# Ada and the first weights in four pieces by columns, with x_lo of four tiles on VectorE

## What was changed

The first ada block comes in four pieces of 256 columns, and the first two weight blocks in four pieces of two row blocks each. TensorE sums the first ada piece directly; the others are added by VectorE in two chains a piece, summed between half tiles, and give the scale of two row blocks. TensorE runs tiles 0 and 1 piece by piece in four banks. ScalarE copies these four results to SBUF (`stage`), and `affine` reads the copies. VectorE makes x_lo of tiles 0 to 3. The shift block comes in the same way; its sums stand within tiles 2 and 3, and the sums of keys times values of the first tiles move to visits 5 to 9. Beside that, key and query loads of the first attention step are issued ahead of the table, and some other loads and stores are reordered.

```diff
-ADA_ROWS = [0, 2, 4, 6, 7, KB]
+PIECES = KB // 2
+ADDED = KB * (2 * PIECES - 1)
...
+KEYS_AT = {(5, 0): [0], (5, 1): [1], (6, 0): [2], (6, 1): [3], (7, 0): [4], (7, 1): [5], (8, 0): [6], (8, 1): [7], (9, 0): [8]}
...
+        staging = [[k_dec[:, 0], f_state[:, 0]], [k_dec[:, 1], b_state0[:]]]
...
-                return bank[(2 * v + n + 2) % 6 if v < B0 else (2 * v + n) % 3]
+                return bank[(2 * v + n + 2) % 6 if v < 3 else (2 * v + n - 5) % 6 if v < B0 else (2 * v + n) % 3]
...
-                rows = slice(ADA_ROWS[q], ADA_ROWS[q + 1])
-                at_least(sp, ada_added, KB * (n - 1) + rows.stop)
-                sp.dma_start(ada[:, rows], a["ada"][n, :, rows]).then_inc(ada_in[q], 16)
-            def load_first(b, half):
-                rows = slice(4 * half, 4 * half + 4)
-                sp.dma_start(raw_first[b][:, rows], a["w_in"][b, :, rows]).then_inc(raw_in[b][half], 16)
+                if n > 0 and q == 0:
+                    sp.wait_ge(ada_summed, 1)
+                if n > 0 and q > 0:
+                    sp.wait_ge(ada_added, KB * q)
+                sp.dma_start(ada[:, q], a["ada"][n, q]).then_inc(ada_in[q], 16)
+            def load_first(b, q):
+                rows = slice(2 * q, 2 * q + 2)
+                i, half = piece_in(b, 2 * q)
+                sp.dma_start(raw_first[b][:, rows], a["w_in"][b, :, rows]).then_inc(raw_in[i][half], 16)
             sp.dma_start(cond[:], a["c"]).then_inc(cond_in, 16)
-            for q in range(len(ada_in)):
+            for to, name in ((norm_gain, "norm_gain"), (b_cols, "b_cols")):
+                sp.dma_start(to[:], a[name]).then_inc(scale_in, 16)
+            for q in range(PIECES):
                 load_ada(0, q)
-            load_first(0, 0)
-            load_xT(0)
-            load_first(0, 1)
-            load_first(1, 0)
-            load_xT(1)
-            load_first(1, 1)
-            for q in range(3):
-                load_ada(1, q)
+                if q == 0:
+                    load_xT(0)
+                for b in range(2):
+                    load_first(b, q)
+                if q == 0:
+                    load_xT(1)
             load_xT(2)
-            for q in range(3, len(ada_in)):
-                load_ada(1, q)
-            for m in range(2):
-                load_x(m)
-                load_trig(m)
+            load_ada(1, 0)
+            load_ada(1, 1)
+            load_xT(3)
+            load_ada(1, 2)
+            load_x(0)
+            load_ada(1, 3)
+            load_x(1)
+            load_trig(0)
+            load_trig(1)
...
-                        load_table(0)
                         load_kT(0)
                         load_queries(0)
-                    if t == 2:
+                        load_table(0)
+                    if t == 5:
                         load_gate_half(0)
                         load_gate_half(1)
+                    if t == 1:
+                        load_queries(1)
+                        load_values(0)
+                        store_y1(A2 - 1)
...
-            for v in range(3):
-                low(v)
+            pool.wait_ge(lo_made, 4)
             x_power(0)
             x_power(1)
-            low(3)
+            low(4)
             x_power(2)
-            low(4)
+            low(5)
             x_power(3)
             x_power(4)
-            for w in range(4, VISITS + 1):
+            for w in range(5, VISITS + 1):
...
+            def stage(v, n):
+                act.wait_ge(projected, 2 * v + n + 1)
+                nc.scalar.activation(staging[v][n], proj_bank(v, n)[:], ACT.Copy).then_inc(staged, 1)
             high(0)
-            for p in range(16):
-                split_hi(p)
-                if p == 7:
-                    high(1)
-            act.wait_ge(small_in, 96)
-            nc.scalar.activation(lg[:], lg[:], ACT.Exp).then_inc(lg_made, 1)
+            for q in range(PIECES):
+                for b in range(2):
+                    split_hi(KB * b + 2 * q)
+                    split_hi(KB * b + 2 * q + 1)
+                    if q == 0 and b == 0:
+                        high(1)
+                if q == 1:
+                    act.wait_ge(small_in, 96)
+                    nc.scalar.activation(lg[:], lg[:], ACT.Exp).then_inc(lg_made, 1)
             high(2)
+            stage(0, 0)
+            stage(0, 1)
+            high(3)
+            stage(1, 0)
+            stage(1, 1)
+            act.wait_ge(expo_made, 1)
+            nc.scalar.activation(expo[:], expo[:], ACT.Exp).then_inc(decays_made, 1)
             square_x(0)
             square_x(1)
-            act.wait_ge(expo_made, 1)
-            nc.scalar.activation(expo[:], expo[:], ACT.Exp).then_inc(decays_made, 1)
-            high(3)
+            high(4)
             take_bias(0)
             square_x(2)
-            high(4)
+            high(5)
...
+            def add_ada(n, q):
+                dve.wait_ge(ada_in[q], 16 * (n + 1))
+                dve.wait_ge(silu_made, 1)
+                acc = [t[:].rearrange("p a n -> p (a n)")[:, q * 2 * P:(q + 1) * 2 * P] for t in (y0, y1)]
+                before = KB * (PIECES * n + q - 1)
+                if n > 0:
+                    dve.wait_ge(ada_summed, q + 1)
+                for k in range(2):
+                    V.tensor_scalar(acc[k], ada[:, q, k], silu_c[:, k:k + 1], None, ALU.mult).then_inc(ada_added, 1)
+                for k in range(2, KB):
+                    dve.wait_ge(ada_added, before + k - 1)
+                    V.scalar_tensor_tensor(out=acc[k % 2], in0=ada[:, q, k], scalar=silu_c[:, k:k + 1], in1=acc[k % 2], op0=ALU.mult,
+                                           op1=ALU.add).then_inc(ada_added, 1)
+                    if n > 0 and q > 0:
+                        if k == 2:
+                            make_shift(q - 1)
+                        if k in (3, 6):
+                            shift(2 * q - 2 + k // 6)
+            def make_scale(q):
+                cols = slice(2 * q, 2 * q + 2)
+                if q == 0:
+                    dve.wait_ge(scale_in, 32)
+                dve.wait_ge(ada_summed, q + 1)
+                V.tensor_tensor(mod[:, 0, cols], bank[7][:, cols], b_cols[:, 0, cols], ALU.add).then_inc(scale_added, 1)
+                dve.wait_ge(scale_added, q + 1)
+                V.scalar_tensor_tensor(out=mod[:, 0, cols], in0=mod[:, 0, cols], scalar=1.0, in1=norm_gain[:, cols],
+                                       op0=ALU.add, op1=ALU.mult).then_inc(mod_made, 1)
+                dve.wait_ge(mod_made, q + 1)
+            def make_shift(q):
+                dve.wait_ge(ada_summed, PIECES + q + 1)
+                V.tensor_tensor(mod[:, 1, 2 * q:2 * q + 2], bank[7][:, KB + 2 * q:KB + 2 * q + 2], b_cols[:, 1, 2 * q:2 * q + 2],
+                                ALU.add).then_inc(mod_made, 1)
+                dve.wait_ge(mod_made, PIECES + q + 1)
...
-            spread_rows(0)
-            for k in range(KB):
-                add_ada(0, k)
-            spread_rows(1)
-            dve.wait_ge(scale_in, 32)
-            dve.wait_ge(ada_summed, 1)
-            V.tensor_tensor(mod[:, 0], bank[7][:, 0:KB], b_cols[:, 0], ALU.add).then_inc(scale_added, 1)
-            dve.wait_ge(scale_added, 1)
-            V.scalar_tensor_tensor(out=mod[:, 0], in0=mod[:, 0], scalar=1.0, in1=norm_gain[:], op0=ALU.add, op1=ALU.mult
-                                   ).then_inc(mod_made, 1)
-            dve.wait_ge(mod_made, 1)
-            for p in range(16):
-                split_lo(p)
             def mean_x(m):
                 s = STAT_SLOTS[m]
                 dve.wait_ge(x_squared, m + 1)
                 V.tensor_scalar(x_sum[:, s:s + 1], x_sum[:, s:s + 1], 1.0 / D, EPS, ALU.mult, ALU.add).then_inc(x_meaned, 1)
-            for k in range(KB):
-                add_ada(1, k)
-            make_exponents()
-            dve.wait_ge(ada_summed, 2)
-            V.tensor_tensor(mod[:, 1], bank[7][:, KB:2 * KB], b_cols[:, 1], ALU.add).then_inc(mod_made, 1)
-            dve.wait_ge(mod_made, 2)
-            for p in range(KB + 3):
-                shift(p)
-                if p == 3:
-                    mean_x(0)
-                    mean_x(1)
+            spread_rows(1)
+            def low(v):
+                dve.wait_ge(hi_made, v + 1)
+                at_least(dve, projected, 2 * (v - 1))
+                V.tensor_tensor(x_lo[:, v % 2], xT[:, v % 2], x_hi[:, v % 2].bitcast(F32), ALU.subtract).then_inc(lo_made, 1)
+            low(0)
+            for q in range(PIECES):
+                if q > 0:
+                    add_ada(0, q)
+                if q in (1, 2):
+                    spread_rows(0, 16 * (q - 1), 16 * q)
+                if q == PIECES - 1:
+                    make_exponents()
+                make_scale(q)
+                for b in range(2):
+                    split_lo(KB * b + 2 * q)
+                    split_lo(KB * b + 2 * q + 1)
+                    if q == 0 and b == 0:
+                        low(1)
```

(235 more changed lines are left out.)

44 lines of the change are left out of this document (12 added, 32 removed).

## The computation

```python
def encoder_layer(x, c, norm_gain, w_ada, b_ada, w_in, na_q_gain, na_k_gain, na_rpb,
                  ret_decay_f, ret_decay_b, ret_out_gain, w_out):
    B, T, _ = x.shape
    mod = jax.nn.silu(c) @ w_ada + b_ada
    shift, scale, gate = jnp.split(mod, 3, axis=-1)
    h = rms_norm(x, norm_gain) * (1 + scale[:, None]) + shift[:, None]
    proj = h @ w_in
    ...
    na = neighborhood_attention(qa, ka, to_heads(va, NA_HEADS), na_rpb)
    ...
    ret = (fwd + bwd).transpose(0, 2, 1, 3)
    ...
    mix = jnp.concatenate([na, ret], axis=-1) @ w_out
    return x + gate[:, None] * mix
```

## Where the time went without the edit

| what | value |
|---|---|
| time, median of 3 runs | 870.59 us (869.89 to 871.08) |
| the profiled execution's own time | 870.71 us |
| its span, slowest core (all cores 859.0 to 868.6) | 868.6 us |
| TensorE busy (matmuls) | 827.5 us, 95% |
| VectorE busy | 534.0 us, 61% |
| ScalarE busy | 316.1 us, 36% |
| GpSimd busy | 258.7 us, 30% |
| TensorE busy in 0:20, 20:30, 30:40, 40:50 us | 0, 3.84, 8.84, 10.00 us |
| DMA moved in 0:10, 10:20, 20:30, 30:40 us | 208, 281, 327, 331 GB/s |
| TensorE busy in 200:868 us | 658.21 us |

### Its profile

The page is one execution under the profiler, slowest core; times in us unless marked ns, Lnnn a source line. Parts: engine busy times, 40 slices in busy tenths (PEclk is TensorE's granted clock), DMA queues, the critical chain, the costliest instruction groups (busy, mean ns, idle before and its releaser), DMA issues.

```text
span 868.6 us, 12310 instructions; the slowest of 8 cores (859.0 to 868.6 us)
## 1 busy us (share of the span) xinstructions
PE 827.5 (95%) x4268; PEld 681.9 (79%) x4268; DVE 534.0 (61%) x981; ACT 316.1 (36%) x636; POOL 258.7 (30%) x179
## 2 busy tenths in 40 slices
PE   0799999999999999999999999999999999999998
PEld 0677888788888788778888888888788888888786
DVE  5896678558876487534446545544577936675742
ACT  0623433334432445334443543433245442423210
POOL 1231312245443233523444354433121131311000
PEclk9999999999999999999999999999999999999999
DMA  8961974369865776799887798762184454457432
GB/s 248 333 230 38 269 222 116 116 188 294 234 168 150 209 217 185 209 268 249 237 254 226 223 274 245 214 194 88 43 295 158 143 211 162 155 176 244 146 102 74
DMA packets 104532, 169.46 MB, mean 195 GB/s; under 512 B 30423, under 2 KB 65239, under 8 KB 100887
## 3 DMA queue, kind: packets, MB, share of 16 engines
q1 hardware_dynamic: 103184, 168.60, 64.1%
q10 hardware_dynamic: 1287, 0.08, 0.1%
HBM read 140.28 MB, written 32.29 MB: 199 GB/s over the span
## 4 chain that ended last, share of the span: by engine, by line
PE 81%; DMA 7%; DVE 5%; SPq 2%; ACT 2%; issue 2%; POOL 1%; DVEq 0%; POOLq 0%; ACTq 0%
PE bank L1646 59%; PE bank L1811 6%; PE bank L1652 3%; PE bank L1768 3%; DMA ada<-in_ada 3%; DMA xT<-in_xT 2%; PE bank L1744 2%; PE bank L1756 2%; DVE bias L1205 2%; DMA rg_in<-rg_d 1%; DMA q_step<-q_d 1%; DMA table<-table_d 1%; SPq L490 1%; PE bank L1688 1%; PE bank L1629 1%
## 5 line engine op out<-in xcount | busy, mean ns | idle before, releaser
L1646 PE MATMUL bank<-w_hi,x_hi 128*128 128x512 f32 x864 | 354.5, 410 | 5.4 <-DVE w_lo L1189 5.0
L1646 PE MATMUL bank<-w_hi,x_lo 128*128 128x512 f32 x864 | 339.8, 393 | 0.0
L1646 PE MATMUL bank<-w_lo,x_hi 128*128 128x512 f32 x864 | 339.7, 393 | 0.0
L794 POOL TENSOR_TENSOR x_lo<-xT,x_hi 128x1024 fp32r<-128x1024 f32 x54 | 129.8, 2403 | 262.9 <-ACT x_hi L888 262.9
L1646 PEld LDWEIGHTS bank<-w_hi,x_hi 128*128 128x128 f32 x864 | 164.2, 190 | 41.9 <-issue 5.2
L1646 PEld LDWEIGHTS bank<-w_hi,x_lo 128*128 128x128 f32 x864 | 163.5, 189 | 36.1
L1646 PEld LDWEIGHTS bank<-w_lo,x_hi 128*128 128x128 f32 x864 | 164.1, 190 | 32.1 <-issue 2.2
L1262 DVE SCALAR_TENSOR_TENSOR y<-bank,x_rstd,bias 128x512 f32<-128x512 f32 x96 | 71.3, 744 | 28.1 <-PE bank L1646 22.1
L888 ACT ACTIVATE x_hi<-xT 128x1024 fp32r<-128x1024 f32 x54 | 57.0, 1055 | 55.0 <-DMA xT<-in_xT 33.3
L995 ACT ACTIVATE probs<-biased,neg_max 128x480 f32<-128x480 f32 x48 | 33.3, 695 | 102.6 <-DVE neg_max L1396 102.5
L816 POOL TENSOR_TENSOR biased<-table,row_mask 128x480 f32<-128x480 f32 x48 | 50.1, 1053 | 69.1 <-ACT probs L995 43.2
(11 more groups left out here) (141 smaller groups left out, 950.7 us busy)
## 6 DMA issues: line engine op xcount, KB each, us to landing
xT<-in_xT SPq DMA_DIRECT2D x54, 512.0 KB, 4.9
x_tok<-in_x SPq DMA_DIRECT2D x32, 512.0 KB, 7.4
w_raw<-in_w_in SPq DMA_DIRECT2D x16, 1024.0 KB, 8.2
table<-table_d SPq DMA_DIRECT2D x24, 480.0 KB, 7.7
kT<-kT_d SPq DMA_DIRECT2D x12, 768.0 KB, 7.0
ada<-in_ada SPq DMA_DIRECT2D x6, 1024.0 KB, 21.1
q_step<-q_d SPq DMA_DIRECT2D x48, 128.0 KB, 5.8
v_step<-v_d SPq DMA_DIRECT2D x24, 240.0 KB, 5.6
```

Of the source, the lines that this page charges most:

```text
L794: nc.gpsimd.tensor_tensor(x_lo[:, v % 2], xT[:, v % 2], x_hi[:, v % 2].bitcast(F32), ALU.subtract).then_inc(lo_made, 1)
L1646: last = T.matmul(to, x[:, par, k], wt[b % 4][:, k], start=(k == 0 and j == 0), stop=(k == KB - 1 and j == 2))
```

## Expected

The prediction took TensorE to bound the kernel, busy 827.5 of 868.6 us, leaving its idle time to win. It summed 870.6 - 8.5 (earlier start) - 2 (key and query loads) = 860 us, 852 to 868 in 8 of 10 cases.

## Measured

Change in run time: +2.3%.

The changed kernel takes 890.29 us (median of 4 runs, 889.87 to 891.07) where the kernel before takes 870.59 us (median) beside it: the ratio is 1.0227 with a 95% interval of 1.0214 to 1.024, 19.7 us slower.

What follows compares the result with a forecast made beforehand.

Steps and rivals of the forecast that it cites:

- The start: First weights: TensorE begins some 13 us earlier on a quarter of them; tiles 0 and 1 done near 50 us, not 55.
- Tile 4 near 75 us instead of 87: TensorE runs tiles 2 and 3 whole before the first bias sum near 73 us; tile 4 may start near 75, not 87.2.
- The second bias sum waits some 4 us: After tile 4's start, the second bias sum on TensorE waits some 4 us for VectorE.
- net start: Start of the kernel: 12 us gained less the 4 us wait for the second bias sum, 8 to 9 us earlier.
- 8 to 9 us earlier, which the TensorE-bound rest keeps: After the start: the rest of the kernel, bound by TensorE, keeps the whole net lead of 8 to 9 us.
- The strongest way to a slower kernel: VectorE's ordered queue delays the first two bias sums 4 us past tile 4's old start, about 875 us; slower: chance 0.07.
- The 2 us from loading keys and queries first: Attention loads ahead of the table: about 2 of the 4.0 us of TensorE's waits on q_step come back.

## Review

### Why the prediction was wrong

860 us were forecast, 852 to 868, and a faster kernel with a chance of 0.87; 890.29 us were measured.

- **The start.** Forecast: TensorE begins some 13 us earlier, is held by VectorE's finer work and has tiles 0 and 1 done near 50 us instead of 55. On core 6 the first projection matmul starts at 18.5 us instead of 29.0 us, 10.5 us earlier: TensorE's own sum of the first ada piece took 7.0 us where its old sum took 3.6 us. Tile 2 starts at 50.7 us instead of 56.0 us. That part held, but it depends on the core: on core 3 it is 52.0 against 54.3 us. A 256-column sum took 479 ns where 0.45 us were extrapolated, and a w_lo 748 ns where 0.94 us were taken.
- **Tile 4 near 75 us instead of 87.** It came at 79.0 us against 87.5 us on core 6, and 4.0 to 6.9 us earlier on the other cores. The first bias sum ahead of it started at 76.4 us where 73 us were forecast. About 3 us of that lead weren't a gain at all: before tile 4 the old kernel had already waited for and run the sums of keys times values of tiles 0 and 1 (from 84.4 to 87.5 us on core 6), which the change only puts off.
- **The second bias sum waits some 4 us.** It waited 5.5 us, and for VectorE, as forecast: results and a rotation stand there ahead of the last shift sums, and one step of the rotation took 2.77 us instead of 0.69 us beside GpSimd's x_lo. Missed was what follows it: for 5 us TensorE was granted half of its clock. So the forecast's net start, 12 - 4 = 8 to 9 us, was too large in itself: behind that wait, at the second half of tile 4, core 6 was 2.6 us ahead, and the other seven stood between 0.9 us ahead and 2.0 us behind.
- **"8 to 9 us earlier, which the TensorE-bound rest keeps".** That the rest keeps the lead is the step of the forecast that failed, and it decides the outcome. The rest isn't bound by TensorE alone: until tile 10 its steps hang on VectorE and ScalarE as well, which take their work in order and in turn wait for TensorE's sums of keys times values. The forecast has no term for the diff's new places of these sums. On core 6 the kernel went from 8.6 us ahead at the start of tile 4, and 2.6 us in its middle, to 20.3 us behind at tile 10, and stayed there to the end.
- **The main cause of the slowdown** is that placement: the sums of keys times values of the first tiles run too late. With these sums alone moved up by one or two half tiles (the last one left), and nothing else changed, the kernel took 872.96 us: 17.3 of the 19.7 us came back. VectorE had stood idle for 21.8 us between 95 and 180 us in front of results whose buffer waited for such a sum, and ScalarE had held x_hi of tile 6 behind a decayed key that waited for one. With x_hi of tile 6 alone put ahead of that key and the one before it, the stop of 4.9 us at tile 6 vanished and the quickest runs took 881.2 to 883.0 us.
- **The second part** is the order of VectorE's queue, in which the last shift sums stand behind results and a rotation; with these sums put first as well, the kernel took 871.07 us, the same as before the change (1.000, 0.9982 to 1.0017).
- **The strongest way to a slower kernel** was named as late first bias sums, 875 us. VectorE's one queue in order was right for the first of the four stops of TensorE between tiles 4 and 10 (5.5 us for the second bias sum); the three after it, 4.9 us for x_lo of tile 6 and 2.3 and 3.8 us for decayed keys near tiles 8 and 9, were not foreseen.
- **The 2 us from loading keys and queries first.** The waits on q_step went (4.0 us on core 7, 2.2 us on core 6 before). On core 6 nothing came of it: 20.3 us behind at tile 20, 21.3 us at tile 52, with other waits in their place. On core 7 the deficit did fall, from 22.5 us at tile 26 to 17.3 us at tile 30. Core 7 was the slowest before and core 6 is the slowest now, so how much of the 2 us the slowest core's time got stays open.

Where the gain of the early start went, once the late sums and the shift sums are put right, is shown in part: on core 6 VectorE is busy for 19.69 of the 20 us after 80 us, some 2 us of it held up by GpSimd, so that the values which the first sums need come late there. That this full queue is the limit is argued from these rows. Whether another order would keep some of the lead wasn't tried.

### What to carry to other kernels

Starting the busiest engine earlier moves every wait that was hidden behind its old start; follow the small work that was put off (here eight short matmuls a tile) to all that its result holds up, buffers included, and to what stands behind that in a queue. Sums of 1.05 us each held VectorE idle for 21.8 us here, since its next result needed their buffer, and kept ScalarE, which owned the next operand of TensorE, waiting too. Compare two traces by the start of the same work unit: the one column of differences shows at which tile a kernel loses its lead, long before the reasons are read.

### What the runs showed of the hardware

A stop of TensorE costs more than its length: after 5.5 us of waiting, the clock granted to core 6 from 90 to 95 us was 0.50, 1.2 GHz, and behind the stop of 4.9 us one projection matmul starts 0.43 us after another (117.77, 118.20 us) where it is 0.23 us at full clock. The Trainium skill, "TensorE: Matmul & The Clock Gate", Part 1, says that the slow clock is the default and that activity releases it; the rows here agree, 0.60 behind the stop of 4.9 us and 1.00 in the 32 us of unbroken work after it.

GpSimd holds VectorE up. Before the change, with x_lo on GpSimd, the first sixteen w_lo took 914 ns each on core 6; with x_lo on VectorE they took 748 ns there, and with x_lo given back to GpSimd in the changed kernel 848 ns. One addition for k_rot beside a GpSimd x_lo, VectorE and GpSimd of the changed kernel on core 6 by the timeline (start us, length us):

```profile
82.16 2.77 DVE L1385 TENSOR_TENSOR k_rot<-rope_products 128x512 f32<-128x512 f32 x1
...
91.50 0.69 DVE L1385 TENSOR_TENSOR k_rot<-rope_products 128x512 f32<-128x512 f32 x1
```
```profile
81.84 2.54 POOL L829 TENSOR_TENSOR x_lo<-xT,x_hi 128x1024 fp32r<-128x1024 f32 x1
```

The same addition takes 0.69 us alone and 2.77 us when it comes while GpSimd runs until 84.38 us: it ends 0.55 us after that. The Trainium skill, "SBUF — State Buffer", section "SBUF: two separate sides", calls the port pair that the two share an exclusive lock, held for a whole instruction; this row agrees. So a subtraction costs VectorE 1.22 us if it makes x_lo itself, and about 2 us of waiting, as in this row, if GpSimd makes it at the wrong moment. This row stands on the chain ahead of the second bias sum: at least about 2 of the 5.5 us that TensorE waits there come from GpSimd (an estimate from the two lengths).
